# A two-layer transformer step on one core: the second layer's modulation chunk as four pieces on four column groups

## The chip, the cores and the metric

The kernel runs on one core of a Trainium2 chip, in one launch, and all of its data is 32-bit float. The metric is the device time of the launch in microseconds. A core has TensorE (PE, matmuls and transposes; PEld are its weight loads), VectorE (DVE), ScalarE (ACT), GpSimd (POOL) and SyncE (SP, which here only issues transfers), a shared on-chip memory of 128 partitions, and the accumulators `ps`, 8 banks of 512 floats in each partition, into which TensorE writes.

## What is computed

The step takes 256 prompt rows and 8x4 sample rows (288 in all, with nine conditioning vectors: one for the prompt and eight for the samples) through two layers of width 1024. Each layer first gets its modulation from the conditioning vectors:

```python
cs = jax.nn.silu(c)
for l in range(DEPTH):                        # DEPTH = 2, D_MODEL = 1024
    mod = cs @ P['w_ada'][l] + P['b_ada'][l]  # (9 rows) x (1024) @ (1024 x 6144)
    sh1, sc1, gt1, sh2, sc2, gt2 = jnp.split(mod, 6, axis=-1)
    h = modulate(rms_norm(x, P['g_pre_mix'][l]), sh1, sc1)
    ...                                       # mixer, gated residual
    h = modulate(rms_norm(x, P['g_pre_ffn'][l]), sh2, sc2)
    ...                                       # feed-forward, gated residual
```

Layer 0 has a mixer of two attentions: a latent one (A, 8 heads; samples read 1024 cached rows through a page table) and a dilated one (B, 8 heads; samples read a cache of 1024 keys and values), and then a dense SwiGLU. Layer 1 has grouped windowed attention with sinks (C) and a mixture of eight experts with two chosen for each row.

## The kernel before

TensorE, VectorE, ScalarE and SyncE each run a program written out by hand, and they meet through semaphores. The order on each engine is the order of the code; there is no scheduler. The program goes: load and transpose the inputs, the first layer's modulation (`ada0`, 25 to 95 us), input projections of layer 0, its attention (`attention0`, some 240 to 616 us), output projection, dense feed-forward, layer 1's projections and attention, and the experts (from about 1250 us to the end).

**The modulation.** `w_ada` of a layer is 1024x6144. It is used in twelve chunks of 512 output columns, each a 2 MB transfer into one of the four slots of the `ring`. `csT` holds the nine conditioning vectors as columns, padded to CB = 32: it is the stationary operand, 128 rows by 32 columns for each of the KD = 8 pieces of the inner dimension, and the weights are the moving operand. A product of 32 stationary columns fills only 32 of the array's 128 columns, so `ada_rows` cuts a chunk's 512 output columns into NT_ADA = 2 pieces of WA = 256: piece g goes to partitions 32g to 32g+31 of `ps`, that is to column group g of the array. For each of 8 values of k it issues one matmul for each piece. The trace shows two MATMUL records and two LDWEIGHTS records for each such 32-bit matmul (and one for a transpose), so a chunk is 8 x 2 matmuls and 32 records.

Then ScalarE copies the 64x256 result to `mrow`, TensorE transposes it in `ada_turn` (WA // P = 2 transposes of 64x128), and VectorE adds the bias and writes four columns of `mod` (`ada1_add`, with the views `turned` and `by_tile`, which put the pieces back in order). The second layer's `mrow` lies in `gqkv` and in `rinv_rstd`, which are free at that time; its accumulator is bank 2.

**Where the second layer's chunks stand.** They are worked off inside layer 0's attention. `units_of_layer0` lists 32 units in rounds of four: Bs (samples, dilated), Bp (prompt, dilated), As (samples, latent), Ap (prompt, latent). `ada1_steps` puts a chunk behind each unit whose successor is an As or a Bs, twelve in all: units -1 (ahead of the loop), 1, 3, 5, ... 21. On TensorE one step of the loop is:

```python
unit_transposes(u)                    # L871, or L875 and L876 for samples; waits for VectorE (pr_done)
if u - 1 in ada1: ada1_turn(...)      # L642; waits for ScalarE's copy (ada_row)
if u + 1 < u1: unit_scores(u + 1)     # scores of the next unit
unit_pv(u)                            # probabilities times values
if u in ada1: ada1_rows(ada1[u])      # the chunk: L635
if u + 2 < u1: cache_tiles(u + 2)     # transposes of cached keys; waits for the loads
```

So between a chunk and the following `unit_transposes(u + 1)` only `cache_tiles(u + 2)` and `unit_turn(u)` could stand, and behind the units that have a chunk both are empty. The probabilities that `unit_transposes(u + 1)` needs come from `unit_scores(u + 1)` by way of VectorE's mask and maximum (L1772, L1779, L1800), ScalarE's exponential and VectorE's scaling (L1815, L1821 for samples, L1818 for prompts). In a step of `unit_pv`, L906 and L908 are those of an As unit, L913 and L914 those of a Bs unit.

**SyncE** issues the loads in the order of `ring_plan`, four slots in turn, and each waits until TensorE is done with what the slot held. In a round of four units this is: modulation chunk, the B values, the latent pages of the next As unit (eight pages, two transfers each: L484 and L486), modulation chunk, the B keys. The B values wait for the As unit before to be finished; the latent pages come right behind them and are consumed by `cache_tiles` two steps ahead of their unit (L806, L807), which is in the Bs unit's step.

Of the kernel before, what the change touches and what calls it, by code (L numbers as in the profile page):

```python
# [19 lines left out]
ACT = mybir.ActivationFunctionType  # L20
AX_X = mybir.AxisListType.X

D, P, KD = 1024, 128, 8
# [10 lines left out]
CB = 32  # L34
NT_ADA = 2
WA = 512 // NT_ADA
NA1 = 12
# [127 lines left out]
def build(nc, t_in, t_out):  # L165
# [5 lines left out]
    ada1 = ada1_steps()  # L171
# [7 lines left out]
    with ctx:  # L179
# [60 lines left out]
        def mixview(n):  # L240
# [16 lines left out]

        mrow = [[scores[0:CB * NT_ADA, i, 0:WA] for i in range(2)],
                [gqkv[0:CB * NT_ADA, 0:WA], rinv_rstd[0:CB * NT_ADA, 0:WA]]]
        probsT = mixview(768).rearrange("p (b n) -> p b n", b=2)  # L260
# [350 lines left out]
        def _(pe):  # L611
# [16 lines left out]

            def ada_rows(w, b, before_last=None):

                for k in range(KD):
                    if k == KD - 1 and before_last:
                        before_last()
                    for g in range(NT_ADA):
                        last = mm(ps[CB * g:CB * g + CB, 512 * b:512 * b + WA], csT[:, k, :], w[:, k, WA * g:WA * g + WA],  # L635
                                  start=(k == 0), stop=(k == KD - 1))
                last.then_inc(ada_done, 1)

            def ada_turn(b, rows):

                for m in range(WA // P):
                    last = tp(bank(b, CB * NT_ADA, CB * NT_ADA * m), rows[:, 128 * m:128 * m + 128],  # L642
                              ident[0:CB * NT_ADA, 0:CB * NT_ADA])
                last.then_inc(ada_tp, 1)

            def ada0():

                def can_turn(i, q, first):
                    pe.wait_ge(ada_row, 4 * i + (q + 1))
                    if q >= 2 or not first:  # L650
                        pe.wait_ge(ada_add, 4 * i + (q - 1))

                def turn(q):
                    ada_turn(6 + q % 2, mrow[0][q % 2])

                def round_(i, first):
                    for q in range(4):
                        pe.wait_ge(s_in[q], 16 * i + 16)
                        if q >= 2 or not first:
                            pe.wait_ge(ada_row, 4 * i + (q - 1))  # L660
                        w = ring[:, q, :].rearrange("p (k m) -> p k m", k=KD)
                        if first and q == 0:
                            ada_rows(w, 4)
                            continue

                        before = (i, q - 1, first) if q else (i - 1, 3, False)
                        ada_rows(w, 4 + q % 2, lambda: can_turn(*before))
                        turn((q - 1) % 4)

                round_(0, True)  # L670
                with pe.Fori(1, 3) as i:
                    round_(i, False)
                can_turn(2, 3, False)
                turn(3)
# [258 lines left out]
            def ada1_rows(j):  # L933
                landed("ada1", j)
                if j:
                    pe.wait_ge(ada_add, 12 + j)
                ada_rows(chunk("ada1", j, 0, 4096).rearrange("p (k m) -> p k m", k=KD), 2)

            def ada1_turn(j):
                pe.wait_ge(ada_row, 13 + j)  # L940
                ada_turn(2, mrow[1][j % 2])

# [326 lines left out]
        def _(act):  # L1269
# [36 lines left out]
            for j in range(12):  # L1306
                act.wait_ge(ada_done, j + 1)
                if j >= 2:
                    act.wait_ge(ada_tp, j - 1)
                fn(mrow[0][j % 2], bank(4 + j % 2, WA, 0, CB * NT_ADA), ACT.Copy).then_inc(ada_row, 1)  # L1310
            t_copies(act, fn_copy, True, 0, 4)
# [113 lines left out]
            def ada1_copy(j):  # L1425
                act.wait_ge(ada_done, 13 + j)
                act.wait_ge(ada_tp, 11 + j)
                fn(mrow[1][j % 2], bank(2, WA, 0, CB * NT_ADA), ACT.Copy).then_inc(ada_row, 1)

# [132 lines left out]
        def _(dve):  # L1562
# [108 lines left out]

            def turned(b):

                return bank(b, 512 // P * CB).rearrange("p (m g c) -> p g m c", m=WA // P, g=NT_ADA)[:, :, :, 0:9]

            def by_tile(x):
                return x.rearrange("p (g m) c -> p g m c", g=NT_ADA)

# [9 lines left out]
            with dve.Fori(0, 3) as i:  # L1688
                for q in range(4):
                    dve.wait_ge(ada_tp, 4 * i + (q + 1))  # L1690
                    V.tensor_tensor(by_tile(mod[:, 0, bass.ds(16 * i + 4 * q, 4), :]), turned(6 + q % 2),
                                    by_tile(vecT[:, bass.ds(16 * i + 4 * q, 4)].unsqueeze(2).broadcast_to([P, 4, 9])),
                                    ALU.add).then_inc(ada_add, 1)
# [129 lines left out]
            def ada1_add(j):  # L1823
                dve.wait_ge(ada_tp, 13 + j)
                V.tensor_tensor(by_tile(mod[:, 1, 4 * j:4 * j + 4, :]), turned(2), by_tile(ada_bias(1, 4 * j, 4)),
                                ALU.add).then_inc(ada_add, 1)
# [233 lines left out]
```

## Time and profile before

| | us |
|---|---|
| median of three runs | 2373.06 (2366.34 to 2376.15) |
| the profiled execution | 2373.7 |
| its span, first to last instruction | 2371.9 |
| TensorE busy in the span | 2164.0 (91%) |
| VectorE, ScalarE busy | 458.5 (19%), 366.3 (15%) |
| DMA, mean over the span | 213 GB/s |
| mean granted clock of TensorE | 0.918 |

A row in order of time gives the start, the duration, the engine, the line of the code, the operation, what it writes and reads, the shapes and how many records were merged. "128*32 128x256" is a stationary operand of 128 rows and 32 columns and a moving one of 128 rows and 256 columns. In square brackets stands how long the engine was idle before it and what released it. PE is TensorE's matmuls, PEld its weight loads, SPq SyncE's queue. The clock is the share of full speed that TensorE was granted. Matmul durations overlap: the distance of two starts, not the duration, tells what one costs in a row of many.

### The profile page before, as it was taken

What the parts mean: (1) busy time and instruction counts of PE and PEld (TensorE: products, weight loads), DVE (VectorE), ACT (ScalarE), POOL (GpSimd) and SP (SyncE); (2) the same over time, 40 slices, a digit from 0 to 9 for tenths busy, and PEclk for the clock granted to TensorE, in tenths of its full rate; (3) what the DMA queues carried; (4) which work ended last, traced back from release to release, by engine and by line L of the source; (5) the groups of instructions that cost most, each with busy time, mean ns of one, the idle gap of its engine ahead of it and who ended that gap; (6) DMA issues with size and microseconds to landing.
All of it is one profiled execution on the core that took longest, in us unless ns stands there. A gap on an engine that the chain in (4) does not pass through costs nothing.

```text
span 2371.9 us, 29511 instructions
## 1 busy us (share of the span) xinstructions
PE 2164.0 (91%) x12505; PEld 1505.8 (63%) x12506; DVE 458.5 (19%) x1336; ACT 366.3 (15%) x1133; POOL 15.8 (1%) x31
## 2 busy tenths in 40 slices
PE   6899999998889998989889989789999989999785
PEld 3435555554667776356689975346996569975342
DVE  1103323332220003144311012111101211012113
ACT  2212222222120001134210001010000100001011
POOL 0000000000000000000000000000000000000000
PEclk9997999997899999955869999999998999989998
DMA  9822364443233344310516749999773997749992
GB/s 352 301 78 68 133 226 141 170 152 115 83 98 125 110 122 166 71 42 1 213 41 248 293 166 368 393 396 391 270 277 142 383 393 272 293 150 360 394 395 114
DMA packets 257266, 504.30 MB, mean 213 GB/s; under 512 B 15273, under 2 KB 72793, under 8 KB 254946
## 3 DMA queue, kind: packets, MB, share of 16 engines
q1 hardware_dynamic: 255362, 496.54, 58.2%
q0 software_dynamic: 1760, 5.62, 0.7%
q8 instruction: 116, 1.90, 0.3%
q14 instruction: 28, 0.23, 0.0%
HBM read 499.12 MB, written 3.02 MB: 212 GB/s over the span
## 4 chain that ended last, share of the span: by engine, by line
PE 78%; DMA 9%; DVE 5%; SPq 4%; issue 2%; ACT 2%; POOL 0%; DVEq 0%
PE ps L1131 14%; PE ps L1113 8%; PE ps L1010 7%; PE ps L1181 7%; PE ps L686 6%; DMA big<-in_w_moe_out 5%; PE ps L737 4%; PE ps L1078 4%; SPq L532 3%; PE ps L1027 3%; DMA big<-in_w_ada 2%; PE ps L853 2%; DMA big<-in_w_moe_in 2%; PE ps L913 2%; PE ps L906 2%
## 5 line engine op out<-in xcount | busy, mean ns | idle before, releaser
L1131 PE MATMUL ps<-big 128*128 128x144 f32 x2688 | 333.3, 287 | 2.7 <-issue 2.7
L1131 PEld LDWEIGHTS ps<-big 128*128 128x128 f32 x2688 | 332.1, 191 | 3.9 <-issue 3.8
L1113 PE MATMUL ps<-big 128*64 128x256 f32 x2240 | 264.5, 394 | 27.1 <-issue 23.5
L1113 PEld LDWEIGHTS ps<-big 128*64 128x64 f32 x2240 | 162.5, 142 | 119.1 <-issue 43.2
L1010 PE MATMUL ps<-work,big 128*128 128x288 f32 x704 | 172.6, 409 | 4.6 <-ACT work L1271 4.6
L1181 PE MATMUL ps<-z,big 128*128 128x144 f32 x1344 | 165.4, 286 | 2.3 <-issue 2.3
L1181 PEld LDWEIGHTS ps<-z,big 128*128 128x128 f32 x1344 | 164.8, 190 | 2.9 <-issue 2.9
L1271 ACT ACTIVATE gqkv<-ps 128x144 f32<-128x144 f32 (+1 forms) x230 | 66.1, 314 | 642.2 <-PE ps L1131 312.3
L1165 PE MATMUL ps<-big,z 128*64 128x512 f32 x560 | 127.7, 598 | 38.1 <-DMA big<-in_w_moe_out 35.1
L1010 PEld LDWEIGHTS ps<-work,big 128*128 128x128 f32 x704 | 134.7, 191 | 42.6 <-issue 5.0
L1271 ACT ACTIVATE z<-ps 128x512 f32<-128x512 f32 (+5 forms) x150 | 62.8, 426 | 639.4 <-PE ps L1181 166.8
L1982 DVE TENSOR_TENSOR z<-ps,gqkv 128x256 f32<-128x256 f32 x224 | 69.0, 334 | 457.7 <-ACT gqkv L1271 457.7
L1165 PEld LDWEIGHTS ps<-big,z 128*64 128x64 f32 x560 | 37.8, 136 | 121.9 <-issue 63.9
L635 PE MATMUL ps<-big,csT 128*32 128x256 f32 x768 | 89.1, 385 | 19.6 <-DMA big<-in_w_ada 19.5
L737 PE MATMUL ps<-big,work 128*128 128x512 f32 (+5 forms) x240 | 90.5, 536 | 3.3 <-ACT work L1271 3.3
L686 PE MATMUL ps<-z,big 128*128 128x288 f32 x352 | 85.6, 406 | 1.0 <-DVE z L1866 1.0
L1271 ACT ACTIVATE big<-ps 128x384 f32<-128x384 f32 (+11 forms) x151 | 54.5, 388 | 189.3 <-PE ps L635 63.0
L635 PEld LDWEIGHTS ps<-big,csT 128*32 128x32 f32 x768 | 44.1, 111 | 57.5 <-DMA big<-in_w_ada 13.5
L686 PEld LDWEIGHTS ps<-z,big 128*128 128x128 f32 x352 | 66.8, 190 | 19.8 <-DVE z L1866 1.4
L1271 ACT ACTIVATE big<-big,nmax 128x256 f32<-128x256 f32 (+3 forms) x88 | 47.9, 545 | 172.3 <-DVE nmax L1800 119.2
L737 PEld LDWEIGHTS ps<-big,work 128*128 128x128 f32 (+1 forms) x240 | 38.4, 163 | 54.8 <-issue 47.4
L1271 ACT ACTIVATE work<-ps 128x288 f32<-128x288 f32 (+4 forms) x116 | 39.3, 368 | 200.9 <-PE ps L686 137.3
(276 smaller groups left out, 2011.4 us busy)
## 6 DMA issues: line engine op xcount, KB each, us to landing
big<-in_w_moe_in SPq DMA_DIRECT2D x112, 2048.0 KB, 14.4
big<-in_w_moe_out SPq DMA_DIRECT2D x56, 2048.0 KB, 19.7
big<-in_w_ada SPq DMA_DIRECT2D x24, 2048.0 KB, 14.2
big<-in_w_ffd_in SPq DMA_DIRECT2D x22, 1024.0 KB, 6.8
big<-in_w_ffd_out SPq DMA_DIRECT2D x8, 1408.0 KB, 7.2
big<-in_cache_b_k SPq DMA_DIRECT2D x8, 1024.0 KB, 9.9
big<-in_cache_b_v SPq DMA_DIRECT2D x8, 1024.0 KB, 5.3
big<-in_cache_mla_ckv SPq DMA_DIRECT2D x64, 128.0 KB, 2.0
```

The costliest lines, as they stand in the source:

```text
L532: sp.dma_start(wslot(q).rearrange("p (f m) -> p f m", f=4), src).then_inc(e_in[q], 16)
L635: last = mm(ps[CB * g:CB * g + CB, 512 * b:512 * b + WA], csT[:, k, :], w[:, k, WA * g:WA * g + WA], start=(k == 0), stop=(k == KD - 1))
L686: last = mm(bank(4 + k % 2, NT), w[:, f, 128 * m:128 * m + 128], rhs[:, f, :], start=(f == 0), stop=(f == nk - 1))
L737: last = mm(bank(nz % 4, w, 0, n), hT[:, k, t0:t0 + n], wt[:, k, :], start=(k == 0), stop=(k == KD - 1))
L1010: last = mm(bank(2 * (f % 2) + g, NT), w[:, g, k, 128 * fb:128 * fb + 128], hT[:, k, :], start=(k == 0), stop=(k == KD - 1))
L1027: last = mm(bank(nz % 4, 512, 0, n), hT[:, k, t0:t0 + n], wt[:, k, :], start=(k == 0), stop=(k == KD - 1))
L1078: last = mm(bank(G_BANK[k // 3], CAP, CAP * (k % 3)), htok[t][0:n, 128 * k:128 * k + 128], pick[0:n, t, 0:CAP], start=(t == 0), stop=(t == 2))
L1113: last = mm(ps[64 * a:64 * a + 64, 512 * b + 256 * g:512 * b + 256 * g + 256], hsel[:, k, 0:NARROW], w[:, k, 256 * a:256 * a + 256], start ...
L1131: last = mm(bank(b, CAP, 256 * g), w[g][:, k, 128 * i:128 * i + 128], hsel[:, k, :], start=(k == 0), stop=(k == KD - 1))
L1165: last = mm(ps[64 * d:64 * d + 64, 512 * 5:512 * 6], actT[:, q, 128 * m + 64 * half:128 * m + 64 * half + 64], w[:, i, 512 * d:512 * d + 5 ...
L1181: last = mm(bank(5 + k // 3, CAP, CAP * (k % 3)), w[:, i, 128 * k:128 * k + 128], act, start=(q == 0 and i == 0 and k % 3 == 0), stop=(q = ...
L1271: return nc.scalar.activation(out, in_, f, **kw)
```

## The change

The number of pieces becomes a property of the layer: `GA = (2, 4)` pieces of `WA = (256, 128)` columns. The first layer's chunks stay as they are. A chunk of the second layer is cut into four pieces of 128 columns on four column groups; it is 8 x 4 matmuls with 128 moving columns in place of 8 x 2 with 256. The result is 128x128 in place of 64x256, ScalarE copies it in one instruction as before, and one transpose of 128x128 takes the place of two of 64x128. VectorE's addition has the same size with another view. Nothing is moved in the order of the program, and no wait is added or taken away.

```diff
-NT_ADA = 2
-WA = 512 // NT_ADA
+GA = (2, 4)
+WA = (256, 128)
...
-        mrow = [[scores[0:CB * NT_ADA, i, 0:WA] for i in range(2)],
-                [gqkv[0:CB * NT_ADA, 0:WA], rinv_rstd[0:CB * NT_ADA, 0:WA]]]
+        mrow = [[scores[0:CB * GA[0], i, 0:WA[0]] for i in range(2)],
+                [gqkv[:, 0:WA[1]], rinv_rstd[:, 0:WA[1]]]]
...
-            def ada_rows(w, b, before_last=None):
+            def ada_rows(l, w, b, before_last=None):
+                n = WA[l]
                 for k in range(KD):
                     if k == KD - 1 and before_last:
                         before_last()
-                    for g in range(NT_ADA):
-                        last = mm(ps[CB * g:CB * g + CB, 512 * b:512 * b + WA], csT[:, k, :], w[:, k, WA * g:WA * g + WA],
+                    for g in range(GA[l]):
+                        last = mm(ps[CB * g:CB * g + CB, 512 * b:512 * b + n], csT[:, k, :], w[:, k, n * g:n * g + n],
                                   start=(k == 0), stop=(k == KD - 1))
                 last.then_inc(ada_done, 1)
 
-            def ada_turn(b, rows):
-                for m in range(WA // P):
-                    last = tp(bank(b, CB * NT_ADA, CB * NT_ADA * m), rows[:, 128 * m:128 * m + 128],
-                              ident[0:CB * NT_ADA, 0:CB * NT_ADA])
+            def ada_turn(l, b, rows):
+                n = CB * GA[l]
+                for m in range(WA[l] // P):
+                    last = tp(bank(b, n, n * m), rows[:, 128 * m:128 * m + 128], ident[0:n, 0:n])
                 last.then_inc(ada_tp, 1)
...
-                fn(mrow[1][j % 2], bank(2, WA, 0, CB * NT_ADA), ACT.Copy).then_inc(ada_row, 1)
+                fn(mrow[1][j % 2], bank(2, WA[1], 0, CB * GA[1]), ACT.Copy).then_inc(ada_row, 1)
...
-            def turned(b):
-                return bank(b, 512 // P * CB).rearrange("p (m g c) -> p g m c", m=WA // P, g=NT_ADA)[:, :, :, 0:9]
+            def turned(l, b):
+                return bank(b, 512 // P * CB).rearrange("p (m g c) -> p g m c", m=WA[l] // P, g=GA[l])[:, :, :, 0:9]
```

The order of instructions on TensorE, behind the chunk of unit 3 (an Ap unit, before a Bs unit). The names are those of the operands; `ring_in0` and the like are the loads, `probs_done` is VectorE's last step. Before:

```order
L893 MATMUL ps<-big,z 128x128
L635 MATMUL ps<-big,csT 32x256 [waits ada_added,ring_in0]
L635 MATMUL ps<-big,csT 32x256 x15
L875 MATMUL ps<-cst,big 128x32 [waits probsT_copied,probs_done]
L875 MATMUL ps<-cst,big 128x32 x4
L876 MATMUL ps<-cst,big 32x32
L642 MATMUL ps<-cst,gqkv 128x64 [waits ada_rows_copied]
L642 MATMUL ps<-cst,gqkv 128x64
L835 MATMUL ps<-big 128x128 [waits scores_copied]
```

and after, where the line numbers are those of the changed file:

```order
L894 MATMUL ps<-big,z 128x128
L636 MATMUL ps<-big,csT 32x128 [waits ada_added,ring_in0]
L636 MATMUL ps<-big,csT 32x128 x31
L876 MATMUL ps<-cst,big 128x32 [waits probsT_copied,probs_done]
L876 MATMUL ps<-cst,big 128x32 x4
L877 MATMUL ps<-cst,big 32x32
L644 MATMUL ps<-cst,gqkv 128x128 [waits ada_rows_copied]
L836 MATMUL ps<-big 128x128 [waits scores_copied]
```

Nothing stands elsewhere: 32 matmuls of half the width are where 16 stood, and one transpose where two stood, with the same waits. Ahead of an As unit it reads the same with seven transposes in place of the four.

On ScalarE the same place, first before, then after:

```order
L1271 ACTIVATE work<-ps 128x2x256 [waits pv_done]
L1271 ACTIVATE gqkv<-ps 64x256 [waits ada_transposed,ada_done]
L1271 ACTIVATE big<-ps 128x160 [waits probs_transposed]
L1271 ACTIVATE big<-ps 32x32
L1271 ACTIVATE big,lsum<-big,nmax 128x128 [waits max_done]
```

```order
L1272 ACTIVATE work<-ps 128x2x256 [waits pv_done]
L1272 ACTIVATE gqkv<-ps 128x128 [waits ada_transposed,ada_done]
L1272 ACTIVATE big<-ps 128x160 [waits probs_transposed]
L1272 ACTIVATE big<-ps 32x32
L1272 ACTIVATE big,lsum<-big,nmax 128x128 [waits max_done]
```

The copy has all 128 partitions and half the elements in each, at the same place in ScalarE's queue.

## Rows read from the trace of the kernel before

**Rows 1.** page's costliest groups (line, engine, out<-in, shapes, count, busy us, mean ns, idle), then line 635 alone (ns min/median/max)
```profile
L635 PE MATMUL ps<-big,csT 128*32 128x256 f32 x768 | 89.1, 385 | 19.6 <-DMA big<-in_w_ada 19.5
...
L635 PE MATMUL ps<-big,csT x768: 379/379/636, 24.7 to 498.0; 128*32 128x256 f32 x192
```

**Rows 2.** busy time by stretch, line 635 alone: stretch, length, PE, PEld, clock, DMA share, GB/s
```profile
236.00:250.00 14.00, 3.68 (x32) 2.23 (x32) 0.87 0.49 172
250.00:520.00 270.00, 40.12 (x352) 19.55 (x352) 0.94 0.46 160
```

**Rows 3.** all engines, the stretch with the twelve chunks: PE, PEld, DVE, ACT, POOL, clock, DMA
```profile
241.90:516.50 274.60, 264.27 (x1547) 153.45 (x1546) 85.34 (x204) 79.46 (x263) 0.00 (x0) 0.94 0.47 165
```

**Rows 4.** who TensorE waited for, 241 to 516 us: us in total, times, longest
```profile
PE ps L875 <- DVE big L1821: 3.7, 7, 0.6
```

**Rows 5.** in order of time (start, us, engine, line, shapes, count), short and long matmuls; L853 alone
```profile
285.96 0.41 PE L853 MATMUL ps<-big 128*32 128x32 f32 x8
...
292.82 4.48 PE L913 MATMUL ps<-big 128*32 128x512 f32 x10
...
298.47 0.27 PE L807 MATMUL ps<-cst,big 128*96 128x128 f32 x1
...
L853 PE MATMUL ps<-big x64: 192/196/196, 241.8 to 569.7; 128*32 128x32 f32 x64
```

**Rows 6.** in order of time, the first chunk before a Bs unit and what follows it
```profile
287.84 3.65 PE L635 MATMUL ps<-big,csT 128*32 128x256 f32 x32
...
289.40 0.56 DVE L1821 TENSOR_SCALAR big<-big,rl 32x672 f32<-32x672 f32 x1
...
291.42 0.49 PE L875 MATMUL ps<-cst,big 32*128 32x32 f32 x5
291.53 0.38 ACT L1271 ACTIVATE gqkv<-ps 64x256 f32<-64x256 f32 x1 [1.88 <-PE ps L635]
...
291.96 0.27 PE L642 MATMUL ps<-cst,gqkv 64*128 64x64 f32 x1
```

**Rows 7.** in order of time, the last of the five chunks before a Bs unit
```profile
474.11 0.56 DVE L1821 TENSOR_SCALAR big<-big,rl 32x672 f32<-32x672 f32 x1
476.13 0.38 PEld L875 LDWEIGHTS ps<-cst,big 32*128 32x128 f32 x5 [0.41 <-issue]
```

**Rows 8.** in order of time, behind a chunk before an As unit (in brackets: idle before)
```profile
313.46 0.76 DVE L1821 TENSOR_SCALAR big<-big,rl 32x1056 f32<-32x1056 f32 x1
...
314.27 0.68 PE L875 MATMUL ps<-cst,big 32*128 32x32 f32 x8 [0.58 <-DVE big L1821]
...
314.91 0.33 PE L642 MATMUL ps<-cst,rinv_rstd 64*128 64x64 f32 x2
...
315.18 0.49 PE L830 MATMUL ps<-big,work 128*128 128x128 f32 x2
```

**Rows 9.** in order of time, last latent page issued and first use, two rounds
```profile
296.33 0.34 SPq L486 DMA_DIRECT2D big<-in_cache_mla_krope  x1
...
298.20 0.20 PEld L806 LDWEIGHTS ps<-cst,big 128*128 128x128 f32 x2 [0.84 <-DMA big<-in_cache_mla_krope]
...
340.31 0.34 SPq L486 DMA_DIRECT2D big<-in_cache_mla_krope  x1
...
344.98 0.44 PE L806 MATMUL ps<-cst,big 128*128 128x128 f32 x2
```

**Rows 10.** granted clock by stretch, columns as in rows 3, and one long wait
```profile
314.70:321.50 6.80, 6.80 (x50) 5.64 (x49) 1.36 (x4) 1.44 (x6) 0.00 (x0) 1.00 0.01 2
321.50:328.40 6.90, 6.81 (x32) 6.31 (x32) 2.00 (x5) 2.24 (x6) 0.00 (x0) 0.51 0.55 195
...
543.40:563.90 20.50, 17.76 (x74) 15.49 (x75) 3.79 (x10) 4.45 (x13) 0.00 (x0) 0.50 0.20 60
...
546.14 1.05 PE L875 MATMUL ps<-cst,big 32*128 32x32 f32 x8 [4.15 <-DVE big L1821]
```

More of the change, by code:

```diff
@@ L653, in turn @@
                 def turn(q):
-                    ada_turn(6 + q % 2, mrow[0][q % 2])
+                    ada_turn(0, 6 + q % 2, mrow[0][q % 2])
                 def round_(i, first):
@@ L662, in round_ @@
                         if first and q == 0:
-                            ada_rows(w, 4)
+                            ada_rows(0, w, 4)
                             continue
                         before = (i, q - 1, first) if q else (i - 1, 3, False)
-                        ada_rows(w, 4 + q % 2, lambda: can_turn(*before))
+                        ada_rows(0, w, 4 + q % 2, lambda: can_turn(*before))
                         turn((q - 1) % 4)
@@ L936, in ada1_rows @@
                     pe.wait_ge(ada_add, 12 + j)
-                ada_rows(chunk("ada1", j, 0, 4096).rearrange("p (k m) -> p k m", k=KD), 2)
+                ada_rows(1, chunk("ada1", j, 0, 4096).rearrange("p (k m) -> p k m", k=KD), 2)
             def ada1_turn(j):
                 pe.wait_ge(ada_row, 13 + j)
-                ada_turn(2, mrow[1][j % 2])
+                ada_turn(1, 2, mrow[1][j % 2])
             def attention0():
@@ L1309, in _ @@
                     act.wait_ge(ada_tp, j - 1)
-                fn(mrow[0][j % 2], bank(4 + j % 2, WA, 0, CB * NT_ADA), ACT.Copy).then_inc(ada_row, 1)
+                fn(mrow[0][j % 2], bank(4 + j % 2, WA[0], 0, CB * GA[0]), ACT.Copy).then_inc(ada_row, 1)
             t_copies(act, fn_copy, True, 0, 4)
@@ L1670, in rope_tmp, with by_tile @@
                 return a, b
-            def turned(b):
-                return bank(b, 512 // P * CB).rearrange("p (m g c) -> p g m c", m=WA // P, g=NT_ADA)[:, :, :, 0:9]
-            def by_tile(x):
-                return x.rearrange("p (g m) c -> p g m c", g=NT_ADA)
+            def turned(l, b):
+                return bank(b, 512 // P * CB).rearrange("p (m g c) -> p g m c", m=WA[l] // P, g=GA[l])[:, :, :, 0:9]
+            def by_tile(l, x):
+                return x.rearrange("p (g m) c -> p g m c", g=GA[l])
             V.memset(csT[:, :, 9:CB], 0.0).then_inc(c_cp, 1)
@@ L1690, in _ @@
                     dve.wait_ge(ada_tp, 4 * i + (q + 1))
-                    V.tensor_tensor(by_tile(mod[:, 0, bass.ds(16 * i + 4 * q, 4), :]), turned(6 + q % 2),
-                                    by_tile(vecT[:, bass.ds(16 * i + 4 * q, 4)].unsqueeze(2).broadcast_to([P, 4, 9])),
+                    V.tensor_tensor(by_tile(0, mod[:, 0, bass.ds(16 * i + 4 * q, 4), :]), turned(0, 6 + q % 2),
+                                    by_tile(0, vecT[:, bass.ds(16 * i + 4 * q, 4)].unsqueeze(2).broadcast_to([P, 4, 9])),
                                     ALU.add).then_inc(ada_add, 1)
@@ L1824, in ada1_add @@
                 dve.wait_ge(ada_tp, 13 + j)
-                V.tensor_tensor(by_tile(mod[:, 1, 4 * j:4 * j + 4, :]), turned(2), by_tile(ada_bias(1, 4 * j, 4)),
+                V.tensor_tensor(by_tile(1, mod[:, 1, 4 * j:4 * j + 4, :]), turned(1, 2), by_tile(1, ada_bias(1, 4 * j, 4)),
                                 ALU.add).then_inc(ada_add, 1)
```

## The prediction, made before the changed kernel was run

> **What bounds the kernel now.** I first looked for where line 635, the modulation's matmul, stands in the program. The page's costliest groups give it 768 records and 89.1 us [rows 1]; the time by stretch splits them: of the 384 records of the second layer's twelve chunks, the first 32 take 3.68 us between 236 and 250 us and the other 352 take 40.12 us up to 520 us, 3.65 us a chunk [rows 2]. So the change touches twelve places, 43.8 us in all, inside the first layer's attention. From 241.9 to 516.5 us TensorE is busy 264.27 of 274.60 us at a mean clock of 0.94, and the 16 DMA engines only 0.47 [rows 3]: that stretch is TensorE's. The question is then what ends last behind each chunk, and the waits answer it: the transposes of line 875, which follow the chunk and need VectorE's finished probabilities, made TensorE wait seven times, 3.7 us in all [rows 4]. Seven of twelve chunks already end before VectorE does.
>
> **The chunk itself.** A matmul with 32 stationary columns and 512 moving ones comes ten times in 4.48 us, so each takes about 0.43 us, 0.84 ns for a moving column, when all go to one group of columns [rows 5]. By that, 256 columns cost 0.215 us. Line 635 gets through 32 records in 3.65 us: less the 0.38 us of the last, (3.65 - 0.38) / 31 = 0.105 us apart, half of 0.215 [rows 1, 6]. So the two column groups run fully beside each other. The changed chunk has 64 records of 128 columns, 0.108 us each in one group. If four groups run beside each other, that is 0.027 us apart. But TensorE must also be fed with twice as many weight loads and matmuls. The shortest spacing that the trace shows is that of line 853's eight matmuls of 32 columns: 0.41 us less the last one's 0.196, by 7, is 0.031 us, with a weight load for each [rows 5]. I take 0.031, since it is measured and the nearest in shape: 63 x 0.031 + 0.27 (a matmul of 128 columns from start to end [rows 5]) = 2.2 us, against 3.65. The bounds are 0.027 (2.0 us) and the 0.105 at which 32 pairs in a row are shown today (6.9 us).
>
> Nothing in this trace uses four groups. The Trainium skill, "TensorE: Matmul & The Clock Gate", Part 3, reports 2.38 times the speed for three column tiles; scaled to four, an estimate from that page is 3.2 times, thus 6.9 / 3.2 = 2.2 us, but no row here shows more than two groups.
>
> **Chunks before a Bs unit (units 3, 7, 11, 15, 19): five.** The first starts at 287.84 and the next transposes come at 291.42. VectorE's last step for them ended at 289.40 + 0.56 = 289.96 [rows 6]. In the other cases such a transpose starts 0.05 us behind VectorE (313.46 + 0.76 = 314.22, then 314.27 [rows 8]), so 290.01 is the earliest start. Rows of 2.2 us end near 290.0 as well. The gain is 291.42 - 290.01 = 1.41 us, and a faster chunk would not add to it. The last of the five reads alike: 474.11 + 0.56 = 474.67, transposes at 476.13 [rows 7]: 1.41.
>
> **Chunks before an As unit (1, 5, ..., 21) and the very first: seven.** Here TensorE has waited 0.58 us for VectorE when the transposes start at 314.27 [rows 8]. VectorE's chain hangs on the scores, which were issued ahead of the chunk, so it doesn't move. Gain: zero; the wait grows from 0.58 to about 2.0 us.
>
> **What is late next.** A few microseconds behind a Bs unit's chunk, TensorE turns the latent cache pages that SyncE has fetched, and SyncE's row of sixteen transfers starts when the As unit before is done, ahead of the chunk. So it is not brought forward by this chunk's gain. The first time, the last page is issued at 296.33 and its consumer starts at 298.20, 1.87 us later, with the transfer named as what released the weight load; the second time it is 340.31 and 344.98, 4.67 us [rows 9]. I read 1.87 us as issue plus landing, with no slack: in the first round the 1.41 us turn into a wait for the page. The other rounds have 2.8 us to spare at the one shown. That leaves 4 x 1.41 = 5.6 us, with 0 and 1.41 as the bounds of the fifth.
>
> **The turn.** Two transposes of 64x128 become one of 128x128. From line 642 to the next line takes 315.18 - 314.91 = 0.27 us [rows 8]; half of it saved twelve times is 1.6, and where the turn now waits for ScalarE's copy (291.53 + 0.38 = 291.91, turn at 291.96 [rows 6]) the copy has half the elements. Some of it is hidden: 0 to 1.6, I take 1.1 us, nearer the upper end since the transposes stand on TensorE's own path. VectorE's addition keeps its 36 elements a row, and the loads, their sizes and their order stay: nothing. The first layer's twelve chunks are as before: nothing.
>
> **Sum.** 5.6 + 1.1 = 6.7 us of gain. The profiled execution took 2373.7 us (span 2371.9), 0.6 above the median of the three runs. 2373.7 - 6.7 = 2367.0 us, 0.3% faster, which is inside the 0.5% that a measurement of this kernel can tell from no change (11.9 us).
>
> **Rival 1, slower: the clock falls in the longer waits.** While TensorE waited 0.58 us ahead of As units, the granted clock stayed at full (2.4 GHz) from 314.7 to 321.5 and fell to half (1.2 GHz) only behind the value matmuls of the As unit, 321.5 to 328.4. In the units without a chunk TensorE waited 4.15 us ahead of 546.14, and the clock was at half from 543.40 to 563.90, all through the As unit's matmuls [rows 10]. The new wait, 2.0 us, lies between the two. If it makes the clock fall, the work from 314.27 to 321.5, where it falls anyway, takes up to twice as long: 7.2 us at each of six As units, a quantity that runs from 0 to 43 us. One fall gives 2367.0 + 7.2 = 2374, two give 2381, and from the third on the kernel is slower by over 0.5%: 2389 to 2410. For it: 2.0 us is nearly half of 4.15, and the chunk's dense work, which now fills the time ahead of the wait, shrinks. Against: the chunk runs right ahead of the wait, while at 546.14 only six small matmuls did, and the matmuls behind it are dense ones.
>
> **Rival 2, slower: feeding.** The eight matmuls at 0.031 us may have been queued beforehand; 64 in a row at less than 0.105 are shown nowhere. At 0.105 a chunk takes 6.9 us, 3.2 more; less the 0.58 us of wait in seven, that is 12 x 3.2 - 7 x 0.58 = 34 us: 2408. It costs from (3.65 - 0.27) / 63 = 0.054 us on, and makes 0.5% from about 0.075.
>
> **Rival 3: no gain, the change doesn't do what it says.** Two groups run at a time and the other two wait, or the spacing is near 0.054-0.06: the chunk keeps its 3.65 to 4 us, 2372 to 2375. A rule of the Trainium skill gives the same end: on the page "TensorE: Matmul & The Clock Gate", Part 1, the sequencer can need about 62 ns for each matmul. By that rule, an estimate, 64 of them take 4.0 us and the sum would be about 2374; line 853's 0.031 us [rows 5] speaks against it.
>
> **Rival 4, faster: the places that I count as zero pay too.** The clock stood at half for 6% of the attention's time on average, thus some (1 - 0.94) x 2 x 274.6 = 33 us at half clock, which lost 16 us [rows 3]. When the rounds get shorter these falls can get shorter or longer; a third of that is 5.5 us, which with 6.7 passes 11.9: 2361 to 2355. Were TensorE's busy time all that counted, 12 x 1.45 = 17 us would come, 2356.
>
> **Chances.** Forecast 0.50; rival 1 with one or two falls 0.17, with three or more 0.10; rival 2 0.05; rival 3 0.08; rival 4 0.10. The forecast's own range, with both bounds of the pages and the turn and some of the clock's wander, reaches a little past the 11.9 us: I move 0.02 to faster. Faster by over 0.5% 0.12, within 0.73, slower 0.15. The range goes from 2359 (most of rival 4 is beyond) to 2385 (two falls, and scatter), which leaves out three falls, rival 2 and half of rival 4, 0.2 together.
>
> **What would show it.** In the profile of the changed kernel a chunk is 64 records in about 2.2 us; the wait for VectorE ahead of As units is 2.0 us, and ahead of Bs units next to nothing; the first Bs round shows a wait for a latent page; the granted clock from 241.9 us to the end of the twelfth chunk is still 0.94. A chunk of over 3.6 us would prove rival 2 or 3, a clock of 0.88 or less in that stretch rival 1, and waits that add up to less than 12 us for line 875 would mean that VectorE's chain moved as well.

## The result, and the profile after

The changed kernel takes 2389.64 us in the median of six runs (2386.39 to 2399.88), against 2373.32 us for the kernel before in its six. The medians are 16.3 us apart; the ratio taken over all the runs is 1.0087, with a 95% interval of 1.0058 to 1.0115, and the ratios below are taken in the same way. It is slower by 0.7% in the medians and 0.9% in the ratio, and I had forecast 2367 us, 0.3% faster. The profiled execution took 2388.3 us (span 2386.5).

The chunk itself did what the change says, and more. In order of time, the first chunk ahead of an As unit, with what follows it:

```profile
259.96 1.95 PE L636 MATMUL ps<-big,csT 128*32 128x128 f32 x64
...
263.37 0.76 DVE L1822 TENSOR_SCALAR big<-big,rl 32x1056 f32<-32x1056 f32 x1
264.19 0.68 PE L876 MATMUL ps<-cst,big 32*128 32x32 f32 x8 [2.27 <-DVE big L1822]
...
264.82 0.33 PE L644 MATMUL ps<-cst,rinv_rstd 128*128 128x128 f32 x1
...
264.99 0.39 PE L831 MATMUL ps<-big,work 128*128 128x128 f32 x2
...
269.24 3.49 PEld L907 LDWEIGHTS ps<-big 128*128 128x128 f32 x16 [0.65 <-issue]
269.25 3.62 PE L907 MATMUL ps<-big 128*128 128x32 f32 x16
```

64 records take 1.95 us, where 32 took 3.65 [rows 6]. The transposes of line 876 begin 0.06 us behind VectorE's last step, as before [rows 8], but TensorE has now waited 2.27 us for it in place of 0.58. The turn is 264.99 - 264.82 = 0.17 us long in place of 0.27. And line 907, the As unit's value matmuls, takes 3.62 us for sixteen records. The same line of a kernel whose clock stays up is further below: 1.97 us.

Ahead of the second Bs unit (the first that has its chunk inside the loop), the gain came as worked out:

```profile
288.94 1.95 PE L636 MATMUL ps<-big,csT 128*32 128x128 f32 x64
291.11 0.49 PE L876 MATMUL ps<-cst,big 32*128 32x32 f32 x5 [0.22 <-DVE big L1822]
...
291.82 0.92 PE L836 MATMUL ps<-big 64*128 64x128 f32 x4
```

From the chunk's start to the transposes are 291.11 - 288.94 = 2.17 us, and 3.58 before [rows 6]: 1.41 us less. The other four read the same to 0.01 us. The waits of TensorE from 236 to 520 us (total, times, longest) answer to [rows 4]:

```profile
PE ps L876 <- DVE big L1822: 16.6, 12, 2.3
PE ps L848 <- DVE z L406: 1.8, 6, 0.3
PE ps L872 <- DVE big L1819: 1.8, 6, 0.3
PE ps L854 <- ACT z L1272: 0.8, 2, 0.4
PE ps L854 <- issue: 0.8, 2, 0.4
PE ps L807 <- DMA big<-in_cache_mla_krope: 0.7, 1, 0.7
```

All twelve chunks are now followed by a wait for VectorE, and one latent page is waited for. None of the waits for VectorE ends later than before: ahead of the As unit the transposes start 4.23 us behind the chunk's start in both kernels. What is slower shows in the clock (stretch, length, PE, PEld, DVE, ACT, POOL, clock, DMA share, GB/s), first the stretch of [rows 3] up to the last chunk, then the whole of layer 0's attention, and three pieces of it:

```profile
241.90:513.50 271.60, 249.73 (x1754) 156.44 (x1752) 78.07 (x186) 72.14 (x246) 0.00 (x0) 0.85 0.45 157
227.50:643.40 415.90, 375.69 (x2337) 234.74 (x2337) 113.49 (x270) 104.71 (x350) 0.00 (x0) 0.81 0.41 141
...
265.70:282.80 17.10, 17.01 (x68) 14.68 (x69) 3.17 (x8) 3.19 (x10) 0.00 (x0) 0.50 0.22 79
316.90:330.60 13.70, 13.70 (x55) 11.99 (x55) 1.93 (x5) 1.87 (x7) 0.00 (x0) 0.50 0.11 29
282.80:316.90 34.10, 30.11 (x259) 15.73 (x260) 11.05 (x26) 10.18 (x35) 0.00 (x0) 1.00 0.57 197
```

The clock falls to half 1.5 us after the wait of 2.27 us has ended and stays there for 17.1 us, until the As unit and the cache transposes behind it are done; at the next As unit it is 13.7 us. Before, it fell only at the end of the As unit's value matmuls or behind them, for 3.4 or 6.9 us [rows 10].

The very first chunk, ahead of the loop, has the same fault. The transposes behind it waited 0.18 us before and wait 1.89 us now, and ten matmuls of 512 moving columns take 6.93 us in place of 4.48. First the kernel before, then the changed one with the stretch at half clock:

```profile
245.85 0.49 PE L875 MATMUL ps<-cst,big 32*128 32x32 f32 x5 [0.18 <-DVE big L1821]
...
247.28 4.48 PE L913 MATMUL ps<-big 128*32 128x512 f32 x10
```

```profile
237.89 0.49 PE L876 MATMUL ps<-cst,big 32*128 32x32 f32 x5 [1.89 <-DVE big L1822]
...
240.28 6.93 PE L914 MATMUL ps<-big 128*32 128x512 f32 x10
```

```profile
238.40:245.20 6.80, 6.80 (x12) 2.07 (x12) 1.36 (x4) 1.36 (x6) 0.00 (x0) 0.50 0.94 363
```

The attention of the kernel before, in its own row:

```profile
235.40:623.80 388.40, 361.70 (x1964) 210.94 (x1965) 113.55 (x270) 106.29 (x350) 0.00 (x0) 0.89 0.43 150
```

It is 415.9 us long after the change and was 388.4: 27.5 us more. Not all of it is seen in the total, since in this one execution the projections ahead of it, which the change doesn't touch, were 8 us shorter (133.0 against 140.9; they too stood partly at half clock, for 10 us after the change and for 30 before) and the experts 5 us. Such scatter between executions is why the medians are taken for the totals and the stage for the cause, and why a price worked out from the stage and one from the medians can differ.

### The profile page after: what moved, and what is told of

The parts are those of the page before. It is cut to its first block, busy times and chain, and to the rows that moved or that the text cites. A ratio compares the mean times of both kernels' runs of the same rounds, so it can differ in the third digit from the quotient of the medians.

```text
span 2386.5 us, 30255 instructions
## 1 busy us (share of the span) xinstructions
PE 2168.1 (91%) x12877; PEld 1526.3 (64%) x12878; DVE 458.5 (19%) x1336; ACT 364.9 (15%) x1133; POOL 15.8 (1%) x31
## 3 DMA queue, kind: packets, MB, share of 16 engines
q8 instruction: 120, 1.97, 0.3%
## 4 chain that ended last, share of the span: by engine, by line
PE 76%; DMA 9%; DVE 5%; SPq 5%; issue 3%; ACT 2%; POOL 0%; ACTq 0%; DVEq 0%
PE ps L1132 14%; PE ps L1011 7%; PE ps L1114 7%; PE ps L1182 7%; PE ps L687 6%; DMA big<-in_w_moe_out 5%; PE ps L738 4%; PE ps L1079 4%; SPq L532 3%; PE ps L1028 3%; PE ps L907 2%; DMA big<-in_w_ada 2%; DMA big<-in_w_moe_in 2%; PE ps L914 2%; PE ps L854 1%
## 5 line engine op out<-in xcount | busy, mean ns | idle before, releaser
L636 PE MATMUL ps<-big,csT 128*32 128x128 f32 (+1 forms) x1152 | 69.7, 315 | 19.7 <-DMA big<-in_w_ada 19.7
## 6 DMA issues: line engine op xcount, KB each, us to landing
big<-in_w_ada SPq DMA_DIRECT2D x24, 2048.0 KB, 13.8
```

The costliest lines, as they stand in the source:

```text
L636: last = mm(ps[CB * g:CB * g + CB, 512 * b:512 * b + n], csT[:, k, :], w[:, k, n * g:n * g + n], start=(k == 0), stop=(k == KD - 1))
```

## The experiments

My theory after this: the shorter chunk leaves a longer wait ahead of each As unit, the clock falls there, and the As unit runs at half. In all the runs below a longer wait and fewer matmuls ahead of it come together, since the time that the chunk doesn't fill is the wait; "the wait" stands for both. The main rival: the four-group matmuls bring the clock down themselves, wherever they stand.

**1. Four groups ahead of Bs units only.** The form of a chunk is chosen by its number; 0 stands for two groups and 1 for four.

```diff
+        def form(j):
+            return 1 if j >= 2 and j % 2 == 0 else 0
...
-                ada_rows(1, chunk("ada1", j, 0, 4096).rearrange("p (k m) -> p k m", k=KD), 2)
+                ada_rows(form(j), chunk("ada1", j, 0, 4096).rearrange("p (k m) -> p k m", k=KD), 2)
```

(and `form(j)` in place of 1 in the turn, the copy and the addition.)

> Four groups only for the five chunks ahead of Bs units; the first chunk and the six ahead of As units stay on two groups. Theory (the longer wait ahead of As units makes the clock fall): the wait ahead of As units is 0.58 us again, the clock from 241.9 us to the last chunk is 0.94 again, and the gain of five chunks shows alone: 2373.7 - 5.6 - 0.5 = about 2367 us. Rival (the four-group matmuls themselves bring the clock down, wherever they stand): five twelfths of the loss of 16 us, 2380 us. Rival (no gain is to be had ahead of Bs units either): 2373 us.

Measured: 2367.48 us, and 2371.47 for the kernel before beside it: a ratio of 0.9977 (0.9961 to 0.9993). The medians are 4.0 us apart; the interval is 2 to 9 us. The time is the theory's 2367 to within half a microsecond, but that nearness is in part luck: I had subtracted 6.1 us from 2373.7, and the kernel before took 2371.5 in the runs beside this one. The attention's row, and its one wait for a latent page:

```profile
234.80:616.00 381.20, 350.90 (x2120) 208.22 (x2120) 113.57 (x270) 105.90 (x350) 0.00 (x0) 0.90 0.45 153
```

```profile
PE ps L813 <- DMA big<-in_cache_mla_krope: 1.9, 1, 1.9
```

388.4 - 381.2 = 7.2 us shorter at a clock of 0.90. So there is a gain of the size that I had worked out, and four-group matmuls alone don't bring the clock down. A part of the 7.2 us is the clock's: 79 us of this attention are at half clock, 86 of the kernel before's.

**2. The other half: four groups for the first chunk and ahead of As units.** The same edit with `0 if j >= 2 and j % 2 == 0 else 1`.

> The other half: four groups for the first chunk and the six ahead of As units, two groups ahead of Bs units. Theory: nothing is gained, and the whole fall of the clock is there: the profile after shows 161 us at half clock in layer 0's attention against 86, which is about 34 us of work, so 2390 to 2400 us, and the half-clock stretches of 14 to 17 us begin in or behind the wait ahead of each As unit. Rival (the four-group matmuls themselves): seven twelfths of the loss, about 2382 us.

Measured: 2413.03 us, ratio 1.0173 (1.0149 to 1.0198). All of the loss is here, and it is larger than in the changed kernel. Attention, and the transposes and value matmuls of the first As unit with the value matmuls of the sixth:

```profile
237.00:662.50 425.50, 387.27 (x2181) 237.77 (x2182) 113.55 (x270) 105.34 (x350) 0.00 (x0) 0.80 0.40 137
```

```profile
273.62 0.68 PE L882 MATMUL ps<-cst,big 32*128 32x32 f32 x8 [2.27 <-DVE big L1828]
...
278.73 3.62 PE L913 MATMUL ps<-big 128*128 128x32 f32 x16
...
536.44 3.62 PE L913 MATMUL ps<-big 128*128 128x32 f32 x16
```

Each of the six As units, the first as well as the sixth, runs its value matmuls at half. The stage is 37 us longer than before, six times 6.2 us. Of the 23 us that separate this kernel from the changed one in the medians, the attention shows 425.5 - 415.9 = 9.6: the gain ahead of Bs units that it lacks, and 7 us more at half clock. The rest lies in stages that neither edit touches: in the two profiled executions the projections ahead of the attention took 142.5 against 133.0 us and the experts 1192.4 against 1183.3. Why is not known. The half-clock stretches at As units are 17.1 us long in all six rounds here and 13.7 us in two of the changed kernel's.

**3. The changed kernel, with the chunk ahead of As units worked off twice.** This test adds work and, by the theory, should still be faster than the changed kernel.

```diff
-                ada_rows(1, chunk("ada1", j, 0, 4096).rearrange("p (k m) -> p k m", k=KD), 2)
+                for again in range(2 if j % 2 else 1):
+                    ada_rows(1, chunk("ada1", j, 0, 4096).rearrange("p (k m) -> p k m", k=KD), 2, None, again == j % 2)
```

(the last argument says whether the semaphore is raised.)

> The changed kernel with each chunk ahead of an As unit worked off twice, one time behind the other (the result is the same): 128 records, about 3.7 us, so the wait for VectorE is about 0.5 us as before the change. It does more work than the changed kernel. Theory: the clock stays at full ahead of As units, and the time is that of my forecast, about 2367 us, 22 us less than the changed kernel with 10 us more of matmuls. Rival (the four-group matmuls themselves bring the clock down): no better than the changed kernel, 2390 us or more.

Measured: 2364.34 us, ratio 0.9968 (0.9950 to 0.9986), 25 us below the changed kernel, of which it does everything and 384 more matmul records. As unit and attention:

```profile
270.62 0.68 PE L877 MATMUL ps<-cst,big 32*128 32x32 f32 x8 [0.53 <-DVE big L1824]
...
274.06 1.97 PE L908 MATMUL ps<-big 128*128 128x32 f32 x16
276.29 1.97 PE L908 MATMUL ps<-big 128*128 128x32 f32 x16
```

```profile
236.00:622.50 386.50, 355.43 (x2721) 222.25 (x2721) 113.54 (x270) 105.31 (x350) 0.00 (x0) 0.88 0.44 151
```

With the wait at 0.53 us again, sixteen value matmuls take 1.97 us: the clock is up. This is the strongest evidence for the theory, since work is added, nothing is taken away but idle time, and the kernel gets faster. It doesn't tell apart whether the missing idle time or the added matmuls keep the clock up; no run here does. It clears the four-group form once more, since here all chunks have it. The very first chunk isn't doubled in this run: its wait is still 1.89 us, and the clock still stands at half for 6.8 us behind it.

**4. The kernel before, two groups, half of the work.** If it is the wait, the number of groups must not matter.

```diff
-            def ada_rows(w, b, before_last=None):
-                for k in range(KD):
+            def ada_rows(w, b, before_last=None, ks=range(KD)):
+                for k in ks:
...
-                ada_rows(chunk("ada1", j, 0, 4096).rearrange("p (k m) -> p k m", k=KD), 2)
+                ada_rows(chunk("ada1", j, 0, 4096).rearrange("p (k m) -> p k m", k=KD), 2, None, range(4, KD))
```

> The kernel before with its two groups, but each of the second layer's chunks adds only the upper four of its eight inner pieces (the second layer's modulation, and what follows from it, isn't the reference's): 16 records, about 1.9 us, as long as the changed chunk. Theory: the clock falls as in the changed kernel, since only the length of the chunk and of the wait counts: about 2390 us. Rival (the four-group form brings it down): 2367 us, since the waits cost nothing.

Measured: 2391.11 us, ratio 1.0079 (1.0054 to 1.0104). Half of the second layer's modulation is left out, and the kernel is 0.8% slower than with all of it. Its waits for VectorE and its attention read like those of the changed kernel:

```profile
PE ps L875 <- DVE big L1821: 17.0, 12, 2.3
```

```profile
236.60:646.90 410.30, 369.90 (x1772) 222.73 (x1773) 113.55 (x270) 106.17 (x350) 0.00 (x0) 0.82 0.41 142
```

**5 and 6. How long may the wait be?** A part of the chunk, four or two of the eight inner pieces, is done once more ahead of the chunk proper and thrown away. The diff shows run 5; run 6 has 2 for the 4.

```diff
+                w = chunk("ada1", j, 0, 4096).rearrange("p (k m) -> p k m", k=KD)
+                for k in range(4 if j % 2 else 0):
+                    for g in range(4):
+                        mm(ps[32 * g:32 * g + 32, 1024:1152], csT[:, k, :], w[:, k, 128 * g:128 * g + 128], start=True, stop=True)
-                ada_rows(1, chunk("ada1", j, 0, 4096).rearrange("p (k m) -> p k m", k=KD), 2)
+                ada_rows(1, w, 2)
```

> The changed kernel with a part of each chunk ahead of an As unit done once more ahead of it, four of the eight inner pieces (thrown away; the result is the same): 96 records, 2.8 us, so a wait of about 1.4 us ahead of As units. It asks from which wait on the clock falls. Theory: somewhere between the 0.6 us at which it stays up and the 2.3 us at which it falls. If it depends on where in the round the chip looks, some rounds fall and others don't: 2370 to 2380 us. If 1.4 us is short enough for all rounds: 2365 us, as with the chunk done twice. If any wait over 1 us brings it down: 2390 us or more.

> The same with two of the eight inner pieces: 80 records, 2.4 us, a wait of about 1.9 us ahead of As units. Theory: more rounds fall than with four pieces, 2380 to 2390 us. If it is all or none: 2365 or 2390 us.

Measured: 2392.93 us with a wait of 1.40 us (ratio 1.0092, 1.0068 to 1.0115) and 2383.63 us with 1.84 us (1.0055, 1.0031 to 1.0079; its twelve runs spread from 2378 to 2406, and the profiled one, 2396.83 us, is the second slowest of them). So 1.40 us is too long already, and the time doesn't follow the length of the wait. Two As units of the kernel with 1.40 us:

```profile
271.12 0.68 PE L876 MATMUL ps<-cst,big 32*128 32x32 f32 x8 [1.40 <-DVE big L1826]
...
276.33 3.62 PE L907 MATMUL ps<-big 128*128 128x32 f32 x16
...
371.77 0.68 PE L876 MATMUL ps<-cst,big 32*128 32x32 f32 x8 [1.40 <-DVE big L1826]
...
375.21 1.97 PE L907 MATMUL ps<-big 128*128 128x32 f32 x16
```

The same wait, and once the clock has fallen when the value matmuls begin and once it hasn't. Counted over the six As units that have a chunk, from the starts of the half-clock stretches and of the value matmuls in each profile:

| kernel | wait ahead of As, us | As units whose value matmuls begin at half clock |
|---|---|---|
| before | 0.58 | 0 of 6 |
| 3, chunk twice | 0.53 | 0 of 6 |
| 5 | 1.40 | 4 of 6 |
| 6 | 1.84 | 4 of 6 |
| changed | 2.27 | 6 of 6 |
| 2, As only | 2.27 | 6 of 6 |
| 4, half of the work | 2.31 | 5 of 6 |
| 1, 7, 8, 9 | 0.58 | 0 of 6 in each |
| 10 (below) | 0.58 | 1 of 6 |

The count of run 6 is that of one of its slow executions, and says little of its median. The last line is the exception among the 42 units with a wait of 0.53 or 0.58 us: run 10 is the kernel of runs 8 and 9 up to that place, and in its first As unit the value matmuls run at half.

```profile
257.18 0.68 PE L882 MATMUL ps<-cst,big 32*128 32x32 f32 x8 [0.58 <-DVE big L1834]
...
261.56 3.62 PE L915 MATMUL ps<-big 128*128 128x32 f32 x16
```

So the wait makes a fall likely or rare, and something else decides the single case. My expectation for run 5 had 2370 to 2380 us for "some rounds fall", and the measured 2393 is above it. The stage doesn't say that four falls cost as much as six:

```profile
234.70:643.30 408.60, 374.29 (x2528) 235.16 (x2529) 113.54 (x270) 104.99 (x350) 0.00 (x0) 0.82 0.42 143
```

It is 7.3 us shorter than the changed kernel's 415.9, with two falls fewer; in these two executions the stages ahead of it took 7.2 us more. What decides inside a round was not tested.

**7. The kernel before, with the last two rounds filled.** These two have no chunk, and TensorE waits 4.15 us ahead of their As units [rows 10]. Matmuls that nobody reads go there: eight ahead of an As unit, four ahead of a Bs unit.

```diff
+                fill = {23: 4, 25: 8, 27: 4, 29: 8}
...
                     if u in ada1:
                         ada1_rows(ada1[u])
+                    if u in fill:
+                        for _ in range(fill[u]):
+                            mm(bank(2, 256), ident, msk[:, 0:256], start=True, stop=True)
```

> The kernel before, with matmuls that nobody reads (full 128x128 operand, 256 columns, 0.43 us each) put where the last two rounds of layer 0's attention have no chunk: eight ahead of each As unit, where TensorE waits 4.15 us, and four ahead of each Bs unit. Theory: those two rounds lose their clock for the same reason as the changed kernel's: the half-clock stretches of 20.5 us at 543 and at 598 us shrink to 3 to 7 us, which is worth about 7 us each: 2373 - 14 = 2359 us. Rival (added matmuls only add work, or the fall there has another reason): 2373 us or more.

Measured: 2357.04 us, ratio 0.9939 (0.9915 to 0.9962). So the last two rounds of the kernel before had the same fault as the changed kernel's other six. The seventh As unit and the attention, which is 13.8 us shorter than before:

```profile
548.71 0.68 PE L875 MATMUL ps<-cst,big 32*128 32x32 f32 x8 [0.51 <-DVE big L1825]
...
552.08 1.97 PE L906 MATMUL ps<-big 128*128 128x32 f32 x16
```

```profile
239.70:614.30 374.60, 358.67 (x2013) 210.23 (x2013) 113.58 (x270) 106.40 (x350) 0.00 (x0) 0.93 0.45 156
```

**8. Both: four groups ahead of Bs units, and the same filling.**

> Both together: four groups ahead of Bs units only, and the same filling in the last two rounds. Theory: the gains add up, 6 and 14 us: about 2353 us, below both kernels. Rival: as in the run before, 2367 us.

Measured: 2347.38 us, ratio 0.9899 (0.9869 to 0.9929): faster than both kernels. The attention:

```profile
235.10:602.30 367.20, 348.06 (x2167) 207.67 (x2167) 113.55 (x270) 105.67 (x350) 0.00 (x0) 0.94 0.46 159
```

388.4 - 367.2 = 21.2 us, 7 of it by the chunks and 14 by the filling, so the two gains add up in the stage. The total is 26 us less than the kernel before's, 6 more than I had expected, which is within the interval.

**9 and 10. The same in layer 1's attention.** From the second layer's projections to the router's matmuls the mean clock is 0.72 in every kernel so far, before:

```profile
949.20:1183.90 234.70, 214.97 (x695) 131.59 (x695) 79.48 (x302) 70.07 (x255) 2.10 (x4) 0.72 0.26 82
```

Two, or four, matmuls that nobody reads go ahead of each C unit's value matmuls, into the half of the unit's output bank that it doesn't use. The diff shows run 9; run 10 has 4 for the 2.

```diff
                 pT = probsT[:, u % 2, :]
+                for _ in range(2 if kind[0] == "C" else 0):
+                    mm(bank(out_bank(u), 256, 256), ident, cst[:, 0:256], start=True, stop=True)
```

> The kernel of the run before (four groups ahead of Bs units, the last two rounds filled) and, in layer 1's attention, two matmuls of 128x128 by 256 columns that nobody reads ahead of each of the 24 units' value matmuls (0.85 us a unit at full clock, 20 us in all). That stage stands at half clock for 120 us with short matmuls and TensorE busy for 111. Theory (idle and thin stretches bring the clock down, dense work keeps it up): if two are enough, the clock rises and the stage is 30 to 40 us shorter, 2310 to 2320 us. If they aren't, the stage is up to 40 us longer, since they run at half clock: 2390 us.

> The same with four such matmuls for each unit, 1.7 us a unit at full clock, 41 us in all. Theory: the clock is surely up; 57 us of the stage's own matmuls at full clock and 41 us of added ones make about 100 us in place of 120, so about 2330 us. If the clock stays at half the stage is 80 us longer, 2430 us.

Measured: with two 2332.20 us, ratio 0.9839 (0.9814 to 0.9864), with four 2352.16 us (0.9931, 0.9913 to 0.9950). The stage with two, then with four:

```profile
930.30:1147.90 217.60, 197.66 (x791) 120.00 (x791) 79.69 (x302) 69.70 (x255) 2.11 (x4) 0.92 0.28 89
```

```profile
921.60:1159.90 238.30, 218.37 (x887) 138.31 (x887) 79.64 (x302) 69.61 (x255) 2.10 (x4) 0.92 0.26 81
```

The long stretch at half clock, before and with two:

```profile
1017.80:1137.30 119.50, 110.88 (x396) 78.55 (x397) 51.98 (x223) 49.25 (x208) 1.11 (x3) 0.50 0.07 25
```

```profile
998.80:1022.70 23.90, 17.40 (x65) 11.52 (x64) 12.52 (x66) 7.68 (x25) 1.21 (x3) 0.50 0.19 70
```

The clock goes from 0.72 to 0.92 with two as with four, and the stage from 234.7 to 217.6 us with two: 17 us, half of what I expected. The added matmuls take 24 x 2 x 0.43 = 21 us, which the expectation had in it; so the stage's own work gained 38 us, and not the 50 to 60 that 30 to 40 us net would have needed. The first 24 us of the stretch are still at half; what makes up the rest of the difference is open. With four the added matmuls take 41 us and eat all of the gain: the stage is 238.3 us. The kernel with two is the best that was run: 39 us, 1.6%, below the kernel before in the runs beside it.

## Why the prediction was wrong

**The bound and the twelve places**: right. **The chunk**: I took 0.031 us for the spacing and got (1.95 - 0.27) / 63 = 0.027 us, the lower bound. Four groups run beside each other with no cost of feeding that shows. That put the chunk at 1.95 us in place of 2.2, and the wait ahead of As units at 2.27 in place of 2.0.

**Bs units, five times 1.41 us**: right, 2.17 against 3.58 us from the chunk to the transposes. **The latent page**: right in kind, one wait in the first round. It is 0.7 us in the changed kernel, where the clock had moved the rounds, and 1.9 us in experiment 1, more than the whole 1.41 us that I had set as its upper bound. **The turn**: over-rated. Ahead of As units it is 0.10 us shorter, six times, 0.6 us. Ahead of Bs units it gains nothing: from the transposes to the next scores are 0.72 us before and 291.82 - 291.11 = 0.71 after. The row of the kernel before:

```profile
338.08 0.49 PE L875 MATMUL ps<-cst,big 32*128 32x32 f32 x5
...
338.80 0.87 PE L835 MATMUL ps<-big 64*128 64x128 f32 x4
```

I had 1.1 us in all, from one row ahead of an As unit. **The sum**: experiment 1, which has the changed form at these five places alone, shows 7.2 us in its attention and 4.0 in its medians, against 5.6 for the chunks. So the gain is there; the agreement of 2367.5 us with the forecast's 2367.0 is in part luck.

**What failed is the line "Gain: zero; the wait grows"**, the step that counted the seven other chunks at nothing. It left out what TensorE does after a longer wait. I had that as rival 1, with the row that shows it [rows 10], the place and a price, and gave it 0.27 with one or two falls as its likelier part. It was six of six. Of the two arguments against it, "the chunk runs right ahead of the wait" is refuted by experiment 5, where a longer chunk and a wait of 1.40 us still fell four times, and "the matmuls behind it are dense ones" by two rows. That of line 907 has sixteen matmuls of only 32 moving columns, whose weight loads take 3.49 of the 3.62 us; I read them as dense because TensorE is busy in them. And behind the very first chunk stand ten matmuls of 512 moving columns, and the clock fell there as well, though for 6.8 us and not 13.7 or more. For that seventh place rival 1 had no fall at all. The argument for it was read correctly and weighed too low.

**Its price**: 7.2 us a fall was an upper end. The changed kernel and experiment 1 differ in the seven chunks. Their attentions give (415.9 - 381.2) / 6 = 5.8 us for each As unit, the fall behind the first chunk included; their medians give (2389.6 - 2367.5) / 6 = 3.7 us. By my price three falls were enough for a loss of 0.5%; by the price from the medians it took most of the six. The range ended at two falls, 2385 us, and the median lies 5 us above it.

**The named signs**: a clock of 0.88 or less in the stretch up to the last chunk was to prove rival 1, and it is 0.85. The waits behind the chunks add up to 16.6 us, over the 12 below which VectorE would have moved too. Rivals 2 and 3 are out by the 1.95 us. Rival 4 was wrong in sign, since the falls that it hoped to shorten grew, but right that there was time to be won from them: experiments 7 and 8 won it.

The Trainium skill, "TensorE: Matmul & The Clock Gate", had two figures in the prediction. The 62 ns for each matmul (Part 1) are given there for a sequencer with hardware decode off, a condition that I had left out. By them 64 would take 4.0 us, an estimate; they take 1.95, so that limit isn't met here. The 2.38 times for three column tiles (Part 3), scaled to four as an estimate, gave 2.2 us; the measured speed is 0.108 / 0.027 = 4 times.

## What to carry to other kernels

Before work on a waiting engine is shortened, look at what the wait turns into. Work that fills a wait can be what keeps the clock up, and then it is worth something though the engine would only have waited in its place. Shorten it only where the next instruction really comes earlier (here five of twelve places, 0.2%), leave it or fill it where it doesn't. And where the granted clock stands at half while the engine is waiting, or is busy with thin matmuls, try a few matmuls that nobody reads. They cost their own time and brought 0.6% in one stage and another 0.6% in the next; twice as many brought nothing there.

## What the runs showed of the hardware

A little more waiting, with as much less work ahead of it, can be enough for the granted clock to fall to half: 0.8 us more (1.40 us in place of 0.58, in a round of some 46 us) put four of six As units at half clock. It isn't a sharp rule: with 0.53 or 0.58 us one of 42 such units fell (run 10), and with 1.40 and 1.84 us two of six stayed up. Once the clock has fallen ahead of the As unit's short matmuls it stays down through all of them, 13.7 to 17.1 us, where it was 3.4 to 6.9; ahead of matmuls of 512 moving columns it was back after 6.8 us. Four matmuls of 32 stationary and 128 moving columns on four column groups run side by side, 0.027 us apart in a row of 64. Work left out can make a kernel slower (experiment 4: half of the second layer's modulation, 0.8% slower) and work added can make it faster (experiments 3, 7, 8 and 9). What stays open: whether it is the idle time or the missing matmuls ahead of it that count, what decides in a single round, why 1.84 us cost less in the medians than 1.40, and why the stages outside the attention took longer in experiment 2.
